# Two stages of a three-layer kernel without the barrier between them: the last head pair's projection steps alternate with the recurrence's first preparations

## The chip, the cores and the metric

The kernel runs on one core of one Trainium2 chip. The metric is the device time of one launch in microseconds (us). The kernel before took 2460.35 us, the median of three runs (2456.99 to 2462.3). Its engines are TensorE (PE: matmuls, and PEld, its weight loads), VectorE (DVE), ScalarE (ACT), GpSimd (POOL) and SyncE (SP). POOL and SP also issue transfers, each on a queue of its own, which it feeds in its program order.

## What is computed

Three layers on 512 tokens of 1024 channels (with 256 context tokens in the first two): an RWKV-7 mixer that scans in both directions, a differential attention, and a third block of mixed attentions. Only the first layer matters here. It makes projections of all 768 tokens, mixes neighbouring tokens, forms per-token decays, and then runs a delta-rule recurrence for 16 heads of 64 channels in two directions:

```python
proj = (h @ w_in).astype(jnp.float32)
mixed = centred_token_shift(...)                       # r, k, v and two low-rank inputs
w_raw = w0 + einsum("btdr,drc->btdc", tanh(lw), w2)
decay = exp(-exp(-softplus(-w_raw) - 0.5))
a = sigmoid(a0 + einsum("btdr,drc->btdc", la, a2))
kk = heads(k * k_k); kk = kk * rsqrt(sum(kk * kk) + 1e-12)
kd = k * (1 + (a - 1) * k_a)
def step(S, inp):
    sa = einsum("bhvk,bhk->bhv", S, kk_t)
    S = S * w_t - sa[..., None] * (kk_t * a_t) + v_t[..., None] * k_t
    return S, einsum("bhvk,bhk->bhv", S, r_t)
```

## The kernel before, in words

Each engine has one program, written out by hand; engines meet through semaphores only. An engine works strictly in its program order. Where two or more strands are to run beside each other, each is a generator that yields between steps, and `pace` (L124) merges the strands of one engine: it always takes the strand whose share of done steps is lowest, so the order is fixed when the program is built.

**Stage one, `Mix` (L629).** The 16 heads are handled as 8 pairs (`gp`, 128 channels each). For a pair, `project` makes four products (weights `wa` by activations `hT`, L259 to L261), and `post` makes what the recurrence needs, in an array `s9` of nine rows: decays (L796 on PE, L808 on ACT, a scan at L916 on DVE), a reciprocal root (L318 on PE, L324 and L326 on ACT, L330 to L352 on DVE), a second low-rank product in two halves (L835 on PE, L878 and L885 on ACT), and a run of elementwise products on DVE (L940 to L964). At its end `pool_post` has POOL store `s9` to a scratch array in DRAM with six transfers (L986), and `pool_bonus` stores two more rows, the bonus and the gate (L993). `together` (L995) runs `project(gp+1)` beside `post(gp)`; `post(7)` has no projection left and runs alone. POOL then waits until all stores have landed (L1100 to L1102).

**The barrier (L356).** PE, DVE, ACT and POOL each drain and count up one semaphore; all five, SP too, wait until it is full. `Scan` lays its arrays over those of `Mix`, so nothing of the second stage may start before.

**Stage two, `Scan` (L1118).** The recurrence goes over 24 units; a unit is a tile of 128 tokens of two pairs in each direction (unit u uses pairs 2(u//6) and 2(u//6)+1). For a unit:

- `sp_fetch` (L1211): eight transfers on SP's queue, `bkv` (L1222) and `ARI` (L1224) in turn, read the stored rows back;
- `prepare`: six steps. PE transposes (L1253) and ACT copies (L1299); PE transposes (L1258, L1260) and ACT copies `vax` (L1302); PE products (L1267) and a masked DVE copy to `NK` (L1328); PE products (L1275) and a masked DVE copy to `BK` (L1333). The masks lie in `rc`, which SP loads at L1736. For odd u from 1 to 11 a row of the next layer's modulation is worked in (64 matmuls, L536), and for even u from 2 to 12 it is turned (L626, L543);
- `invert`: 16 steps, a chain between PE (L1404 to L1463), ACT (L1476 to L1494) and DVE (`E1` at L1509, then five masked copies to `Y` at L1520);
- `chain`: two steps that carry the state (PE L1567 and L1572, DVE L1586), and for pairs that are complete a `readout`.

`together` of `Scan` (L1706) first runs `prepare(0)` alone, then the first eight steps of unit 0's inverse beside `prepare(1)`, then unit 0's other eight steps, the first eight of unit 1 and `prepare(2)` side by side, and then one round for each unit. POOL first clears or fills `NK`, `ARI`, `E1`, `Y` and `BK` (L1766 to L1771).

Of the kernel before, what the change touches and what calls it, by code (L numbers as in the profile page):

```python
# [47 lines left out]
def constants():  # L48
# [61 lines left out]
    "w_raw0 w_raw1 w_raw2 w_hi w_lo prod evac_a evac_v bar tables "  # L110
    "pad_zero omu_made mix_sum mix_own mix_done "
    "kk_raw kk_sq kk_unit la_mm a_sig kd_fac kd_made bonus_v bonus_mm bonus_out st_out0 st_out1 bg_out0 bg_out1 "
# [11 lines left out]
def pace(*gens):  # L124
    left = [[0, n, g] for g, n in gens]
    while left:
        x = min(left, key=lambda x: (x[0] + 1) / x[1])
        x[0] += 1
        try:
            next(x[2])  # L130
        except StopIteration:
            left.remove(x)

# [17 lines left out]
class Place:  # L151

    def __init__(self, nc, ctx, T):
# [11 lines left out]
        self.pcA = self.sb(ctx, "pcA", [8, 24])  # L165
        self.ident, self.ones, self.blk = self.C("ident"), self.C("ones"), self.C("blk")
# [187 lines left out]


def barrier(K):  # L356

    K.at["bar"] += 4
    v = K.at["bar"]

    def meet(e, works=True):
        if works:
            e.drain().then_inc(K.s.bar, 1)
        e.wait_ge(K.s.bar, v)
    return meet
# [262 lines left out]

class Mix:  # L629


    def __init__(self, K, c):
        self.K, T = K, K.T
        self.hT = (K.sb(c, "hTh", [8, NT], F32R), K.sb(c, "hTl", [8, NT], F32R))
# [12 lines left out]
        self.lw2 = K.sb(c, "lw2", [2, 1024])  # L647
        self.tl, self.la = K.sb(c, "tl", [NT]), K.sb(c, "la", [NT])
        self.omu = K.sb(c, "omu", [2, 26])
# [3 lines left out]
        self.s9 = [K.sb(c, f"s9{i}", [9, NT]) for i in range(2)]  # L653
        self.kb = [K.sb(c, f"km{i}", [NT]) for i in range(2)]
        self.gbuf = [K.sb(c, f"gbuf{i}", [2, NT]) for i in range(2)]
        self.sqb = K.sb(c, "sqb", [3, NT])
        self.omka = K.sb(c, "omka", [8])

        self.wp, self.er = K.sb(c, "wp", [2, 780]), K.sb(c, "er", [2, 780])
        self.keep = K.sb(c, "keep", [780])  # L660
# [238 lines left out]
    def dve_post(self, e, gp):  # L899
# [14 lines left out]
        for d in range(2):  # L914
# [21 lines left out]
        yield  # L936
        for d in range(2):
# [28 lines left out]
    def pool_post(self, e, gp):  # L966
        K, s, u = self.K, self.K.s, gp % 2
        S9 = self.s9[u]
# [13 lines left out]
        yield  # L982
        e.wait_ge(s.prd_v, 8 * gp + 8)
# [3 lines left out]
        yield  # L987
# [7 lines left out]
    def together(self, project, post, bonus=lambda gp: None):  # L995
# [4 lines left out]
        run(post(7))  # L1000
# [15 lines left out]
    def pe(self, e):  # L1016
# [11 lines left out]
        for c in (4, 5):  # L1028
# [3 lines left out]
                      lambda gp: self.pe_bonus(e, gp))  # L1032

    def act(self, e):
# [20 lines left out]
        self.together(lambda gp: self.act_project(e, gp), lambda gp: self.act_post(e, gp))  # L1055

    def dve(self, e):
# [10 lines left out]
        for c in (4, 5):  # L1068
# [10 lines left out]
                      lambda gp: self.dve_bonus(e, gp))  # L1079

    def pool(self, e):
# [10 lines left out]
        for d in range(2):  # L1092
# [6 lines left out]
                      lambda gp: self.pool_bonus(e, gp))  # L1099
        for u in range(2):  # L1100
            e.wait_ge(self.st_out[u], 384)
            e.wait_ge(self.bg_out[u], 64)  # L1102
# [15 lines left out]
class Scan:  # L1118
# [5 lines left out]
    def __init__(self, K, c):  # L1124
# [3 lines left out]
        self.room = K.sb(c, "room", [2936])  # L1128
        self.bkv = K.sb(c, "bkv", [2, 2, 3, 2, 2, 64])
        self.mod = Tiled(K, 1, K.sb(c, "wm1", [4, 8, 128]), K.sb(c, "mrow1", [128]))  # L1130
# [4 lines left out]
        self.E1, self.D1 = K.sb(c, "E1", [4, 2, 64]), K.sb(c, "D1", [4, 2, 64])  # L1135
        self.Y = K.sb(c, "Y", [5, 2, 256])
        self.DE = K.sb(c, "DE", [2, 2, 2, 512])
        self.E6 = K.sb(c, "E6", [2, 256])
        self.Z = K.sb(c, "Z", [2, 512])
        self.V = K.sb(c, "V", [2, 2, 256])  # L1140
        self.vax = K.sb(c, "vax", [3, 2, 4, 2, 64])
        self.QG = K.sb(c, "QG", [2, 2, 2, 4, 64])
        self.gap = K.sb(c, "gap", [1280])
        self.S = K.sb(c, "S", [2, 4, 64])
        self.oTs = K.sb(c, "oT", [2, 2, NT])
        self.bgl = K.sb(c, "bgl", [2, NT])
        self.ros = K.sb(c, "ro", [3, NT])
# [63 lines left out]
    def sp_fetch(self, e, u):  # L1211
        K, s, w, g, i = self.K, self.K.s, u % 2, u // 6, 2 * (u % 4)
        if u >= 2:
# [27 lines left out]
    def pe_prepare(self, e, u):  # L1241
# [7 lines left out]
        self.free(e, i)  # L1249
        self.fetched(e, u)  # L1250
# [28 lines left out]
        if u in range(1, 12, 2):  # L1279
            self.free(e, i + 4)  # L1280
            self.mod.pe_row(e, u // 2, ps[:, 0, 256:384])
        yield
        if u in range(1, 12, 2):
            self.mod.row_out(e, u // 2)
# [7 lines left out]
    def act_prepare(self, e, u):  # L1292
# [7 lines left out]
        yield  # L1300
        e.wait_ge(s.pp_mm, i + 2)
# [4 lines left out]
        if u in range(1, 12, 2):  # L1306
            if u > 1:

                e.wait_ge(s.pp_mm, self.turn_use[u - 1] + 1)
            self.mod.act_row(e, u // 2, ps[:, 0, 256:384])  # L1310
# [3 lines left out]
    def dve_prepare(self, e, u):  # L1314
        s, ps, w, i = self.K.s, self.K.psum, u % 3, self.pp_use[u]
        if self.turn(u) is not None:
            e.wait_ge(s.pp_mm, self.turn_use[u] + 1)
            self.mod.dve_out(e, self.turn(u), ps[:, 0, 0:8])
            if u == 12:
# [3 lines left out]
        if u == 0:  # L1323
            e.wait_ge(s.s_zero, 5)
# [15 lines left out]
    def pool_prepare(self, e, u):  # L1340
        for z in range(6):
# [55 lines left out]
    def pe_invert(self, e, u):  # L1397
# [3 lines left out]
        if u >= 2:  # L1401
            e.wait_ge(*self.iv_at(u - 2, v=8))
        for c, j in TILES:
# [49 lines left out]
        if u:  # L1453

            e.wait_ge(s.ch_s, 2 * u)
            e.wait_ge(s.ch_o, u)
# [1753 lines left out]
```

## Time and profile before

| | us |
|---|---|
| median of the runs before | 2460.35 (2456.99 to 2462.3) |
| the profiled execution, whole | 2467.71 |
| its span, first to last instruction | 2465.9 |
| busy: PE / PEld / DVE / ACT / POOL | 2071.1 / 1585.2 / 1325.5 / 1119.8 / 681.7 |

All times of the rows are microseconds from the start of the profiled execution's span. Its 7.4 us over the median are taken as spread over the run; differences within it are carried over to the median as they are. A row of the timeline gives an instruction's start, its duration, the engine, the line and what it writes and reads; a bracket tells how long the engine had been idle and what released it. The granted clock is 1.00 where TensorE runs at 2.4 GHz and 0.50 where it runs at 1.2 GHz.

### The profile page before, as it was taken

The page shows a single profiled execution, that of the slowest core. Times are in us where ns is not written, and L with a number is a line of the kernel's source. Part 1 is how long each engine was busy: PE and PEld are TensorE (multiplying, and loading weights), DVE is VectorE, ACT ScalarE, POOL GpSimd, SP SyncE. Part 2 cuts the span into 40 slices and gives each one's busy share as a digit, 9 for nine tenths or more (in the row PEclk, how much of TensorE's full clock was granted, in tenths as well). Part 3 has the DMA queues.
Part 4 walks back from the last instruction along what each step waited for, and adds up shares of the span by engine and source line. Part 5 has one row for each costly group of instructions (what it writes and reads, how often), then busy time and mean ns, then how long its engine had stood idle before and what let it go on. Part 6 is the DMA issues. An engine that isn't in the chain of part 4 may idle for free.

```text
span 2465.9 us, 56685 instructions
## 1 busy us (share of the span) xinstructions
PE 2071.1 (84%) x24540; PEld 1585.2 (64%) x24540; DVE 1325.5 (54%) x2205; ACT 1119.8 (45%) x1861; POOL 681.7 (28%) x407
## 2 busy tenths in 40 slices
PE   5899999178888888787979999987898888898888
PEld 3777777167666766665767666655666665666666
DVE  2268788334344445444166666672456752466752
ACT  4367676233333333333255454552455553455552
POOL 1243443300011011023332222223434332443432
PEclk8999999589889999998999999988999998999998
DMA  7224453743432232313321111112222211222122
GB/s 289 70 88 154 134 171 91 220 115 102 114 97 67 69 77 53 80 42 146 90 90 56 52 56 52 43 35 94 68 78 72 74 60 63 74 83 71 61 69 69
DMA packets 156153, 221.33 MB, mean 90 GB/s; under 512 B 84481, under 2 KB 109313, under 8 KB 155137
## 3 DMA queue, kind: packets, MB, share of 16 engines
q1 hardware_dynamic: 144800, 174.45, 22.8%
q0 software_dynamic: 9952, 40.11, 5.4%
q8 instruction: 194, 3.18, 0.5%
q10 hardware_dynamic: 1152, 3.15, 0.3%
q14 instruction: 55, 0.44, 0.1%
HBM read 164.98 MB, written 42.21 MB: 84 GB/s over the span
## 4 chain that ended last, share of the span: by engine, by line
PE 40%; DVE 12%; ACT 8%; issue 6%; POOL 2%; DMA 1%; DVEq 0%; ACTq 0%; POOLq 0%; SPq 0%
PE ps L259 6%; PE ps L261 6%; PE ps L260 6%; PE ps L2279 2%; PE ps L2816 2%; PE ps L2239 1%; PE ps L2793 1%; PE ps L1372 1%; ACT p L2299 1%; PE ps L398 1%; DVE Y L1520 1%; ACT wbh L239 1%; PE ps L1362 1%; DVE pc L2882 1%; DVE Rc L352 1%
## 5 line engine op out<-in xcount | busy, mean ns | idle before, releaser
L244 POOL TENSOR_TENSOR wbl<-wb,wbh 128x1024 fp32r<-128x1024 f32 x128 | 308.6, 2412 | 649.4 <-ACT wbh L239 645.6
L259 PE MATMUL ps<-hTh,wah 128*128 128x512 f32 (+1 forms) x512 | 180.5, 353 | 17.8 <-POOL wal L244 10.7
L1520 DVE COPY_PREDICATED Y<-rc,ps 128x512 f32<-128x512 int32 x120 | 85.1, 730 | 198.0 <-ACT DE L1484 136.9
L259 PE MATMUL ps<-hT2h,wbh 128*128 128x512 f32 x416 | 180.0, 433 | 12.2 <-POOL wbl L244 12.2
L260 PE MATMUL ps<-hTl,wah 128*128 128x512 f32 (+1 forms) x512 | 174.9, 342 | 0.0
L261 PE MATMUL ps<-hTh,wal 128*128 128x512 f32 (+1 forms) x512 | 174.7, 341 | 0.0
L259 PE MATMUL ps<-hT1h,wbh 128*128 128x512 f32 (+1 forms) x432 | 168.0, 389 | 3.1 <-POOL hT1l L2420 3.1
L239 ACT ACTIVATE wbh<-wb 128x1024 fp32r<-128x1024 f32 x128 | 134.6, 1052 | 68.8 <-PE ps L1958 43.4
L261 PE MATMUL ps<-hT2h,wbl 128*128 128x512 f32 x416 | 164.5, 396 | 0.0
L260 PE MATMUL ps<-hT2l,wbh 128*128 128x512 f32 x416 | 163.7, 393 | 0.0
L346 POOL TENSOR_TENSOR ro<-ro 128x256 f32<-128x256 f32 (+1 forms) x12 | 11.9, 994 | 548.4 <-DVE ro L330 548.4
L261 PE MATMUL ps<-hT1h,wbl 128*128 128x512 f32 (+1 forms) x432 | 156.4, 362 | 0.0
L260 PE MATMUL ps<-hT1l,wbh 128*128 128x512 f32 (+1 forms) x432 | 156.1, 361 | 0.0
L244 POOL TENSOR_TENSOR wal<-wa,wah 128x1024 fp32r<-128x1024 f32 x34 | 103.2, 3036 | 180.9 <-ACT wah L239 180.9
L259 PEld LDWEIGHTS ps<-hTh,wah 128*128 128x128 f32 x512 | 99.7, 195 | 42.2 <-issue 17.9
L1481 ACT ACTIVATE DE<-ps 128x512 f32<-128x512 f32 x96 | 57.1, 595 | 127.6 <-PE ps L1394 127.1
L1484 ACT ACTIVATE DE<-ps 128x512 f32<-128x512 f32 x96 | 57.3, 597 | 114.0 <-PE ps L1372 112.9
L260 PEld LDWEIGHTS ps<-hTl,wah 128*128 128x128 f32 x512 | 99.7, 195 | 11.0 <-issue 1.4
L261 PEld LDWEIGHTS ps<-hTh,wal 128*128 128x128 f32 x512 | 99.6, 195 | 10.6
L2299 ACT ACTIVATE p<-ps,st,rqa 128x768 f32<-128x768 f32 x64 | 63.5, 992 | 91.9 <-DVE st L2343 90.9
L259 PEld LDWEIGHTS ps<-hT2h,wbh 128*128 128x128 f32 x416 | 78.9, 190 | 40.6 <-POOL wbl L244 15.9
L259 PEld LDWEIGHTS ps<-hT1h,wbh 128*128 128x128 f32 x432 | 81.6, 189 | 28.0 <-issue 10.5
(402 smaller groups left out, 5351.5 us busy)
## 6 DMA issues: line engine op xcount, KB each, us to landing
wb<-in_w_in SPq DMA_DIRECT2D x56, 512.0 KB, 3.5
s_str_dram<-s POOLq DMA_DIRECT2D x48, 576.0 KB, 8.8
wm<-in_ada SPq DMA_DIRECT2D x48, 512.0 KB, 6.0
bkv<-s_str_dram SPq DMA_DIRECT2D x96, 192.0 KB, 3.1
wa<-in_rw_in SPq DMA_DIRECT2D x34, 512.0 KB, 4.2
wb<-in_da_in SPq DMA_DIRECT2D x32, 512.0 KB, 3.5
ARI<-s_str_dram SPq DMA_DIRECT2D x96, 128.0 KB, 3.2
wb<-in_w_out SPq DMA_DIRECT2D x16, 512.0 KB, 3.5
```

Source lines behind the costliest of these rows:

```text
L239: e.activation(self.hi[:, n % 2], self.raw[:, n % 3], ACT.Copy).then_inc(self.K.s.w_hi, 1)
L244: e.tensor_tensor(self.lo[:, n % 2], self.raw[:, n % 3], self.hi[:, n % 2].bitcast(F32), ALU.subtract).then_inc(self.K.s.w_lo, 1)
L259: e.matmul(z, wh[:, k, :], hi[:, k, a:b], start=k == 0, stop=False)
L260: e.matmul(z, wh[:, k, :], lo[:, k, a:b], start=False, stop=False)
L261: m = e.matmul(z, wl[:, k, :], hi[:, k, a:b], start=False, stop=k == 7)
L352: e.scalar_tensor_tensor(out=r, in0=M, scalar=1.5, in1=r, op0=ALU.subtract, op1=ALU.mult, reverse0=True).then_inc(self.r, 1)
L1481: e.activation(self.DE[:, u % 2, 1 - l % 2, :, 0:256], banks[:, :, 0:256], ACT.Copy).then_inc(a, 1)
L1484: e.activation(self.DE[:, u % 2, 1 - l % 2, :, 256:512], banks[:, :, 256:512], ACT.Copy).then_inc(a, 1)
L1520: e.copy_predicated(self.Y[:, l - 1], twice(self.mY[l - 1]), banks[:, :, 0:256]).then_inc(v, 1)
L2279: m = e.matmul(psum[:, 3, :], v[:, n, :], self.aT[b][:, n, :], start=n == 0, stop=n == 5)
L2299: e.activation(self.p[cc][z % 3][:, :], psum[:, 4 + 2 * cc:6 + 2 * cc, :].rearrange("p a n -> p (a n)")[:, 0:768], ACT.Exp, scale=self.rq[ ...
L2816: m = e.matmul(psum[64 * j:64 * j + 64, 6, q0:512], v[:, y, 64 * j:64 * j + 64], self.aT[(2 * P + j) % 3][:, y, q0:512], start=y == 0, sto ...
```

## The change

The barrier and its four drains go. The two stages' arrays are laid out anew, so that an array of `Scan` lies over one of `Mix` that is read no more at that time; what is left of such overlaps is guarded by single waits (on all products, on stores that have landed, on steps of the last pair).

In program order on PE, ACT, DVE and POOL, the steps of `post(7)` after the first two now alternate, 8 shares to 20, with `fill`: `prepare(0)`, and then the first eight steps of unit 0's inverse beside `prepare(1)`. `bonus(7)` follows, then the third part of `Scan.together`, from where on the order is as before.

The six transfers that store pair 6 move from POOL's queue (end of `post(6)`) to SP's, behind unit 0's fetch and the load of `rc` and ahead of unit 1's fetch. SP begins as soon as all products are made. `rc` is loaded behind unit 0's fetch, no longer ahead of it. In `post(7)` POOL stores at the end, as before. The modulation's rows move by two units: rows at odd u from 3 to 13, turned at even u from 4 to 14, their loads accordingly. POOL's clears become part of `prepare(0)`. The diff, cut to what the text speaks of:

```diff
     def together(self, project, post, bonus, fill):
         run(project(0))
         for gp in range(7):
             pace((post(gp), 8), (project(gp + 1), 12))
-        run(post(7))
+        last = post(7)
+        run(some(last, 2))
+        pace((last, 8), (fill, 20))
         bonus(7)
...
+        if gp == 7:
+            yield
+            yield
+        if gp != 6:
+            self.store(e, gp)
+        yield
+
+    def store(self, e, gp):
+        s = self.K.s
         e.wait_ge(s.prd_v, 8 * gp + 8)
         e.wait_ge(s.mix_done, 5 + 3 * gp)
         for n in range(6):
-            e.dma_start(K.T["str"][gp, n], S9[:, :, 128 * n:128 * n + 128]).then_inc(self.st_out[u], 16)
+            e.dma_start(self.K.T["str"][gp, n], self.s9[gp % 2][:, :, 128 * n:128 * n + 128]).then_inc(
+                s.st_sp if gp == 6 else self.st_out[gp % 2], 16)
...
+    def fill(self, prepare, first):
+        yield from prepare(0)
+        yield from paced((some(first, 8), 8), (prepare(1), 6))
...
-        inverts = {}
+        inverts = {0: first}
-        run(prepared(0))
-        pace(inverse(0, 8), (prepared(1), 6))
         pace(inverse(0, 8), inverse(1, 8), (prepared(2), 6))
...
     def sp(self, e):
-        e.dma_start(self.rc[:, :], K.T["rc"]).then_inc(K.s.tables, 16)
+        e.wait_ge(s.prod, self.mix.W.used(33))
         for u in range(24):
             self.sp_fetch(e, u)
+            if u == 0:
+                e.dma_start(self.rc[:, :], K.T["rc"]).then_inc(s.tables, 16)
+                self.mix.store(e, 6)
+            if u == 2:
+                e.wait_ge(s.la_mm, 32)
             for q in self.chunks(u):
                 self.mod.load(e, q)
...
     def pool_prepare(self, e, u):
+        if u == 0:
+            e.wait_ge(s.prod, self.mix.W.used(33))
+            e.memset(self.NK[:, :, :, :], 0.0).then_inc(s.s_zero, 1)
+            e.memset(self.BK[:, :, 0:2], 0.0).then_inc(s.s_zero, 1)
+            yield
+            e.wait_ge(s.tables, 32)
+            e.wait_ge(s.mix_done, 26)
+            e.tensor_copy(self.ARI[:, 8]...).then_inc(s.s_zero, 1)
+            e.tensor_copy(self.E1...).then_inc(s.s_zero, 1)
+            for z in range(4):
+                yield
+            e.wait_ge(s.st_sp, 96)
+            e.tensor_copy(self.Y...).then_inc(s.s_zero, 1)
...
     def act_prepare(self, e, u):
+        if u == 1:
+            e.wait_ge(s.st_sp, 96)          # ahead of the vax copy
     def act_invert(self, e, u):
+        if u == 0:
+            e.wait_ge(s.st_sp, 96)          # ahead of the first DE copy
+            e.wait_ge(self.mix.bg_out[0], 64)
     def pe_invert(self, e, u):
+        if u == 1:
+            e.wait_ge(s.bonus_out, 16)
     def turn(u):
-        return u // 2 - 1 if u in range(2, 13, 2) else None
+        return u // 2 - 2 if u in range(4, 15, 2) else None
     def chunks(u):
-        return range(2 * u, 2 * u + 2) if u < 12 else ()
+        return range(2 * u - 4, 2 * u - 2) if 2 <= u < 14 else ()
     def dve_output(self, e, u):
+            if u == 0:
+                e.wait_ge(self.mix.st_out[1], 384)
```

## Rows read from the trace of the kernel before

**Rows 1.** Page, the span in 40 slices: PE busy, clock granted (tenths).

```profile
PE   5899999178888888787979999987898888898888
PEclk8999999589889999998999999988999998999998
```

**Rows 2.** Stretches around the barrier: length; busy time by engine; clock; DMA share; GB/s.

```profile
456.00:474.00 18.00, 0.00 (x0) 0.00 (x0) 0.36 (x1) 0.00 (x0) 6.25 (x7) 0.50 0.83 240
474.00:486.00 12.00, 0.00 (x0) 0.00 (x0) 0.27 (x1) 0.00 (x0) 5.74 (x4) 0.50 0.89 276
486.00:498.00 12.00, 8.07 (x116) 6.73 (x120) 1.41 (x2) 2.05 (x2) 2.89 (x2) 0.50 0.77 220
```

**Rows 3.** Waits from 424 to 520: who for whom, total, times, longest.

```profile
PE ps L1253 <- DMA ARI<-s_str_dram: 32.9, 1, 32.9
...
DVE S L1756 <- POOLq L363: 18.7, 1, 18.7
```

**Rows 4.** Timeline of the last pair's steps, some of its rows.

```profile
424.24 1.13 PE L796 MATMUL ps<-tl,lw 64*128 64x512 f32 x4
...
436.72 1.01 DVE L330 TENSOR_SCALAR sqb<-ps 128x256 f32<-128x256 f32 x2
...
437.79 2.08 PE L835 MATMUL ps<-la,lw 64*128 64x512 f32 x4 [6.08 <-DVE sqb L330]
...
441.92 1.22 PE L835 MATMUL ps<-la,lw 64*128 64x256 f32 x4 [2.05 <-ACT s L878]
...
444.74 0.96 DVE L940 TENSOR_TENSOR s<-s,km 128x768 f32<-128x768 f32 x1 [0.76 <-ACT s L885]
...
455.35 1.01 DVE L896 TENSOR_TENSOR gbuf<-ps,s 128x256 f32<-128x256 f32 x2
455.73 5.95 POOL L986 DMA_DIRECT2D s_str_dram<-s  x6 [15.94 <-DVE s L964]
```

**Rows 5.** Timeline behind the barrier, some of its rows.

```profile
474.96 0.33 SPq L1736 DMA_DIRECT2D rc<-in_rc  x1
...
486.13 1.94 PE L1253 MATMUL ps<-con,bkv 128*128 128x128 f32 x8 [32.93 <-DMA ARI<-s_str_dram]
...
491.25 1.02 ACT L1302 ACTIVATE vax<-ps 128x1024 f32<-128x1024 f32 x1 [2.06 <-PE ps L1260]
...
497.88 1.29 DVE L1333 COPY_PREDICATED BK<-rc,ps 128x1024 f32<-128x1024 int32 x1 [2.11 <-PE ps L1275]
...
499.22 1.12 PE L1253 MATMUL ps<-con,bkv 128*128 128x128 f32 x4 [0.56 <-DVE BK L1333]
...
510.17 1.93 PE L536 MATMUL ps<-wm,s 128*2 128x128 f32 x64 [0.63 <-DVE BK L1333]
...
518.45 0.72 DVE L1520 COPY_PREDICATED Y<-rc,ps 128x512 f32<-128x512 int32 x1 [3.66 <-ACT DE L1484]
```

**Rows 6.** Transfers issued from 380 to 520: KB each, median us to landing.

```profile
s_str_dram<-s POOLq DMA_DIRECT2D x18, 576.0 KB, 8.8
...
bkv<-s_str_dram SPq DMA_DIRECT2D x16, 192.0 KB, 3.6
s_bg_dram<-gbuf POOLq DMA_DIRECT2D x3, 768.0 KB, 13.1
ARI<-s_str_dram SPq DMA_DIRECT2D x16, 128.0 KB, 3.9
rc<-in_rc SPq DMA_DIRECT2D x1, 1184.0 KB, 5.2
```

**Rows 7.** Timeline of DVE: the first state step of units 1 to 4.

```profile
573.45 0.42 DVE L1586 TENSOR_TENSOR S<-ps,pcA 128x256 f32<-128x256 f32 x1 [3.49 <-PE ps L1572]
...
597.48 0.42 DVE L1586 TENSOR_TENSOR S<-ps,pcA 128x256 f32<-128x256 f32 x1 [1.84 <-PE ps L1572]
...
627.72 0.42 DVE L1586 TENSOR_TENSOR S<-ps,pcA 128x256 f32<-128x256 f32 x1 [5.29 <-PE ps L1572]
...
650.84 0.42 DVE L1586 TENSOR_TENSOR S<-ps,pcA 128x256 f32<-128x256 f32 x1 [1.84 <-PE ps L1572]
```

More of the change, by code:

```diff
@@ L132, in pace @@
             left.remove(x)
+            continue
+        yield
+def pace(*gens):
+    for _ in paced(*gens):
+        pass
 def run(gen):
@@ L993, in pool_bonus, with together @@
         e.dma_start(K.T["bg"][gp], self.gbuf[u][:, :, :]).then_inc(self.bg_out[u], 16)
-    def together(self, project, post, bonus=lambda gp: None):
+    def together(self, project, post, bonus, fill):
         run(project(0))
@@ L1014, in sp, with pe @@
             self.W.load(e, n)
-    def pe(self, e):
+    def pe(self, e, fill):
         K, s = self.K, self.K.s
@@ L1098, in pool @@
         self.together(lambda gp: self.pool_project(e, gp), lambda gp: self.pool_post(e, gp),
[L1099 to L1102, printed above, removed]
+                      lambda gp: self.pool_bonus(e, gp), fill)
 FWD, BWD = (0, 1, 2, 3, 4, 5), (1, 0, 5, 4, 3, 2)
@@ L1456, in pe_invert @@
             e.wait_ge(s.ch_o, u)
+        else:
+            e.wait_ge(s.sg_sig, 32)
         for d, c in QUADS:
@@ L1703, in sp_bg, with together @@
             e.wait_ge(s.ro_p, 2 * gp)
+        else:
+            e.wait_ge(self.mix.st_out[1], 384)
+        e.wait_ge(self.mix.bg_out[gp % 2], 16 * (gp // 2 + 1))
         e.dma_start(self.bgl[:, :, :], self.K.T["bg"][gp]).then_inc(s.bg_in0, 16)
-    def together(self, prepare, invert, chain, readout):
+    def fill(self, prepare, first):
+        yield from prepare(0)
+        yield from paced((some(first, 8), 8), (prepare(1), 6))
+    def together(self, first, prepare, invert, chain, readout):
         def prepared(u):
@@ L1773, in pool @@
+    def pool(self, e, first):
+        self.together(first, lambda u: self.pool_prepare(e, u), lambda u: self.none_invert(e, u),
                       lambda u: self.none_chain(e, u), lambda gp: self.pool_readout(e, gp))
@@ L3096, in _ @@
         def _(e):
-            mix.pool(e)
-            to_scan(e)
-            scan.pool(e)
+            first = scan.none_invert(e, 0)
+            mix.pool(e, scan.fill(lambda u: scan.pool_prepare(e, u), first))
+            scan.pool(e, first)
             mid.pool(e)
@@ L3105, in _ @@
         def _(e):
-            mix.act(e)
-            to_scan(e)
-            scan.act(e)
+            first = scan.act_invert(e, 0)
+            mix.act(e, scan.fill(lambda u: scan.act_prepare(e, u), first))
+            scan.act(e, first)
             mid.act(e)
@@ L3114, in _ @@
         def _(e):
-            mix.dve(e)
-            to_scan(e)
-            scan.dve(e)
+            first = scan.dve_invert(e, 0)
+            mix.dve(e, scan.fill(lambda u: scan.dve_prepare(e, u), first))
+            scan.dve(e, first)
             mid.dve(e)
@@ L3123, in _ @@
         def _(e):
-            mix.pe(e)
-            to_scan(e)
-            scan.pe(e)
+            first = scan.pe_invert(e, 0)
+            mix.pe(e, scan.fill(lambda u: scan.pe_prepare(e, u), first))
+            scan.pe(e, first)
             mid.pe(e)
```

158 lines of the change are left out of this document (86 added, 72 removed).

## The prediction

> **What bounds the kernel now.** I read the 40 slices first: PE is busy at 0.8 or more nearly everywhere except around slice 7, where it falls to 1, and the granted clock falls to its lower level with it [rows 1]. The cut by stretches shows what lies there. From 456 to 474 no engine computes (POOL's 6.25 us are issues of transfers) while the DMA engines are busy at 0.83; from 474 to 486 only POOL's clears run, DMA at 0.89; then PE comes back at 1.2 GHz (0.50) [rows 2]. The waits name both holes: DVE stands 18.7 us until POOL lets the barrier go, and PE stands 32.9 us until unit 0's last array lands [rows 3]. So the stage is a chain: last product over at 424.24; pair 7's steps to 456.36 (455.35 + 1.01) [rows 4]; its stores land and the barrier opens, SP's first issue at 474.96; unit 0 landed at 486.13; preparation and the first half of the inverse, up to the fourth mask copy of unit 0 at 518.45 [rows 5]. I call that last point the **join**: from there both kernels run the same order, save the modulation rows. The change is worth what it takes off the join, and at most 94 us (518.45 - 424.24) are in question.
>
> **The change, part by part.** *Removed:* the wait for pair 7's stores and the barrier (456.36 to 474.96, 18.6 us), and the fetch behind it (to 486.13, 11.2 us): 29.8 us in which nothing but transfers ran [rows 4, 5]. The stores still happen. Pair 7's are issued in 5.95 us [rows 4] when DVE is done, and land up to 13.1 us later [rows 6]; their first reader in time is the guard ahead of unit 0's output copy, which lies between the first state steps of units 0 and 1, so no sooner than about a round (24 us) ahead of 573.45 [rows 7], 31 us behind the join. Hidden, with some 12 us to spare. The new places of the arrays change no instruction's shape: nothing.
>
> *Unit 0's fetch* now starts at 424.3, when the products end. Before, it and `rc`, 1280 + 1184 KB (eight transfers, four of each size), took 11.2 us from issue to use [rows 5, 6]. At 276 GB/s [rows 2] `rc` is 4.4 us of that, so 6.8 us without it; from above, 4.8 us for its bytes plus one landing of 3.9 us [rows 6], 8.7. I take 432.
>
> *Preparation 0* took from 486.13 to the end of its second mask copy at 499.17, 13.0 us with PE at 1.2 GHz [rows 2, 5]; I leave it at that clock, since PE has little to do here, so it ends at 445.0. Its steps stand ahead of pair 7's in every program. ACT's two copies stand ahead of the pair's root: `vax` ends 6.1 us in (492.27 - 486.13), at 438.1, and the root's logarithms and powers follow. DVE's two mask copies stand ahead of its part of the root, which began at 436.72 [rows 4] and now begins at 445.0. PE's first half of the low-rank product follows DVE's first step by 1.07 us and takes 2.08 [rows 4]: over at 448.2, 8.3 us later than before. POOL's copies wait for `rc`, with pair 6's bonus store queued behind; `Y`'s copy waits for pair 6's store, with the decay copies and pair 7's store behind it. Neither is asked for before unit 1's steps, so I count nothing; without that cover it is the lateness of `rc`, 5.2 us [rows 6].
>
> *Unit 1's fetch* is where the new order bites. PE's second half of the low-rank product (L835, 441.92 before [rows 4]) stands behind unit 1's first transposes. On SP's queue unit 1 stands behind unit 0, `rc` and now pair 6's six stores of 576 KB: 1280 + 1184 + 3456 + 1280 KB, and 768 KB of pair 6's bonus come in on POOL's queue [rows 6]; 7968 KB are 29.6 us at 276 GB/s and 34.0 at 240 [rows 2], so 454 to 458 from 424.3. I take 455, near the rate of the stretch in which SP's queue ran. A store from SP's queue has no row; POOL's stores are its nearest.
> That transfers of SP's queue come in order is seen once: `rc`, issued first, was landed and in use while PE still waited for unit 0 [rows 2, 5]. The Trainium skill ("DMA: Bandwidth & Descriptors", Queues, rings and completion order) says the same of one ring, and that the DMA engines take turns between queues; that speaks against moving the store to the queue of the fetch that is awaited. By it unit 1 lands at 455 as in my sum; if a queue's transfers overtook each other it would be there by 448, the join at 475 and the time at 2423.
>
> *Pair 7's tail.* From 455 PE makes unit 1's transposes (1.94), half as many for the inverse (1.0) and the low-rank half (1.22), all at 1.2 GHz [rows 4, 5]: over at 459.2 against 443.14. From there the tail took 13.2 us, to 456.36, nearly all on DVE without a gap [rows 4]. Between its products now stand three mask copies of the inverse (0.72) and two of unit 1's preparation (1.29): 4.7 us [rows 5]. The three of the inverse each wait for PE and ACT, the way the one at the join waited 3.66 us [rows 5]; DVE can't run ahead to its products meanwhile. Between 0 and 3 x 3.66, I take 5 us, as part of each wait falls beside products that run over. The join: 459.2 + 13.2 + 4.7 + 5 = 482.1, with 477 and 488 as ends. **Gain 36.4 us.**
>
> *The modulation rows.* Row and turn of units 1 and 2 leave the stretch ahead of the join, one pair (13 and 14) comes into a later round. The sum above already leaves out the row's 1.93 us (510.17 [rows 5]). Between the first state steps a round with a row took 30.24 us (597.48 to 627.72), its neighbours 24.03 and 23.12 [rows 7]: 6.2 to 7.1 us dearer, 1.93 if only the matmuls count. I take 6.5.
>
> **Sum:** 36.4 - 6.5 = 29.9 us. From the profiled execution's 2467.71 that is 2437.8; carried to the median of the runs, 7.4 below it, 2460.35 - 29.9 = 2430.
>
> **The rivals.** *It overlaps fully.* If unit 1 arrives early and the mask copies never wait, DVE bounds the stretch: 456.36 plus four copies at 1.29 and four at 0.72, the join at 464.4, gain 54.0 - 6.5, time **2413**. For it: DVE alone is busy in most of the tail. Against: PE and ACT are in order too, and the order puts a step that awaits a transfer ahead of the pair's critical one.
>
> *It does not overlap, only the hole goes.* Every strand waits at each crossing, so that tail and fill cost as if one after the other: 456.36 + 32.3 (486.13 to 518.45) = 488.7, gain 29.8 - 6.5 = 23.3, time **2437**. For it: PE was at 1.2 GHz with sparse work [rows 2] and the new order keeps its work sparse for longer.
> The Trainium skill ("TensorE: Matmul & The Clock Gate", HAM oscillation) says that bursts of matmuls parted by waits for transfers each begin at the lower clock again. By it PE is at 0.50 from about 435 to past the join, and this rival is what it gives; the trace has 0.50 from 456 to 498 with waits of that kind. If the clock came back at 470 the time would be my forecast or a little under.
>
> *Not what it says.* The steps alternate in the program, but unit 1 lands so late that the second half of the pair runs where the fill used to. The gain is used up when unit 1 lands at 484.8 (27.1 us, 482.1 - 455, ahead of 518.45 - 6.5): between 480 and 490 there is no difference, **2460**.
>
> *Slower.* The place is SP's queue: pair 6's store is new to it, and unit 1's fetch, then the modulation's, stand behind. If the six stores run one at a time at the 8.8 us that each took on POOL's queue [rows 6], they take 52.8 us; behind unit 0 (8 us) and `rc` (5.2) they end at 490, unit 1 is there at 499 (8.7), the join is at 526, and with the rows' 6.5 the time is **2474**. It decides from a landing at 490. Against it: POOL issued six in 5.95 us, and they and the bonus went out together at 240 GB/s [rows 2, 4].
>
> **How the numbers follow.** A measurement of this kernel can tell about 0.2%, 5 us, from no change. Chances: the forecast 0.57; full overlap 0.15; no overlap 0.20; not what it says 0.04; slower 0.04. The likeliest is the forecast, 2430. Its own ends are the waits (477 to 488), the landing (454 to 458) and the row (1.9 to 7.1): about 2422 to 2439. The range takes in full overlap at its lower end and a no-overlap case with 7 us more at its upper, 2412 to 2444. Faster has the first three cases, 0.92; the same 0.04; slower 0.04.
>
> **What would show it.** In the profile after: no engine-wide hole; unit 0's first transposes at about 432; the first low-rank half over at about 448, released by DVE's root; unit 1's transposes released by a transfer at about 455 and the second low-rank half right behind; DVE's last products over at about 481 and the join at 482; one more round of about 30 us. Wrong would be: unit 1 there before 448, or the tail held by something else (pair 6's store awaited by ACT, `rc` by DVE or POOL); a clock that is back before 455; or a later stage that changes its length.

## The result and the profile after

The changed kernel took **2432.77 us** (median of four runs, 2426.26 to 2437.8) against 2461.32 for the kernel before, run beside it: a ratio of 0.9868, 95% interval 0.9844 to 0.9892. The prediction was 2430. The profiled execution of after took 2437.8, its span 2436.0; that is 29.9 us under the profiled execution of before.

The page's slices of after, the same two rows as [rows 1]: PE busy and granted clock.

```profile
PE   4899999578887878877899999978899888899878
PEclk8999999899999999988999999989999988999998
```

The slice with 1 has become a 5, and the clock's 5 an 8. Now that stretch cut by what happens in it (length; busy time of PE, PEld, DVE, ACT, POOL; clock; DMA share; GB/s), as in [rows 2]:

```profile
424.00:434.00 10.00, 6.40 (x26) 2.98 (x25) 7.55 (x10) 5.63 (x8) 5.25 (x2) 1.00 0.80 206
434.00:460.00 26.00, 10.96 (x136) 7.48 (x135) 15.66 (x17) 12.47 (x16) 5.65 (x6) 0.61 1.01 283
460.00:480.00 20.00, 13.16 (x348) 9.64 (x345) 16.19 (x20) 7.47 (x12) 0.76 (x1) 0.91 0.59 178
480.00:490.66 10.66, 9.57 (x282) 7.98 (x282) 4.16 (x6) 5.84 (x8) 5.72 (x7) 1.00 0.91 245
490.66:494.23 3.57, 0.00 (x2) 0.00 (x1) 0.00 (x0) 0.01 (x1) 0.00 (x0) 1.00 0.99 293
```

There is no stretch of 30 us any more in which only transfers run. From 434 to 460 the DMA engines are full (283 GB/s) while the engines work beside them. A new hole is the last row: 3.57 us in which practically no engine computes.

Some rows of the timeline of after, the landmarks of [rows 4, 5] in their new places (start, duration, engine, line, operation; in brackets the idle time before it and what ended it):

```profile
425.12 0.39 SPq L1241 DMA_DIRECT2D bkv<-s_str_dram  x1
430.17 15.48 SPq L1001 DMA_DIRECT2D s_str_dram<-s  x6
433.49 1.06 PE L1274 MATMUL ps<-con,bkv 128*128 128x128 f32 x8 [1.04 <-DMA ARI<-s_str_dram]
442.62 1.34 DVE L1359 COPY_PREDICATED BK<-rc,ps 128x1024 f32<-128x1024 int32 x1 [2.11 <-PE ps L1296]
444.92 2.08 PE L838 MATMUL ps<-la,lw 64*128 64x512 f32 x4 [1.51 <-DVE sqb L338]
449.92 2.97 POOL L1382 COPY Y<-rc 128x2560 f32<-128x2560 f32 x1 [10.61 <-DMA s_str_dram<-s]
456.71 1.94 PE L1274 MATMUL ps<-con,bkv 128*128 128x128 f32 x8 [9.71 <-DMA ARI<-s_str_dram]
459.43 1.08 PE L838 MATMUL ps<-la,lw 64*128 64x256 f32 x4
461.46 0.69 PE L1416 MATMUL ps<-D,NK 64*64 64x64 f32 x32
462.23 0.73 DVE L1578 COPY_PREDICATED Y<-rc,ps 128x512 f32<-128x512 int32 x1 [8.53 <-PE ps L1416]
478.86 1.02 DVE L899 TENSOR_TENSOR gbuf<-ps,s 128x256 f32<-128x256 f32 x2
480.06 0.68 DVE L1578 COPY_PREDICATED Y<-rc,ps 128x512 f32<-128x512 int32 x1
490.09 0.57 PE L1416 MATMUL ps<-DE,NK 64*64 64x64 f32 x22
494.23 0.49 PE L1416 MATMUL ps<-DE,NK 64*64 64x64 f32 x9 [3.57 <-issue]
509.88 0.42 DVE L1648 TENSOR_TENSOR S<-ps,pcA 128x256 f32<-128x256 f32 x1 [1.84 <-PE ps L1634]
```

Unit 0 is in use at 433.49, preparation 0 ends at 443.96 (442.62 + 1.34), the first low-rank half at 447.0. Then PE stands 9.71 us for unit 1, until 456.71. The second half ends at 460.5 and the **join** (L1578 is L1520 of before) is at 480.06: 38.4 us ahead of the 518.45 of [rows 5]. At unit 0's first state step the lead is 36.6 (546.48 in before, 509.88 here); the hole of 3.57 us lies between. At the last state step it is 37.4 (1143.06 against 1105.66), at the end of the span 29.9.

### The profile page after: what moved, and what is told of

The parts are those of the page before. It is cut to its first block, busy times and chain, and to the rows that moved or that the text cites. A ratio compares the mean times of both kernels' runs of the same rounds, so it can differ in the third digit from the quotient of the medians.

```text
span 2436.0 us, 56698 instructions
## 1 busy us (share of the span) xinstructions
PE 2072.6 (85%) x24540; PEld 1589.1 (65%) x24540; DVE 1322.3 (54%) x2205; ACT 1118.9 (46%) x1861; POOL 676.8 (28%) x401
## 3 DMA queue, kind: packets, MB, share of 16 engines
q8 instruction: 194, 3.18, 0.6%
## 4 chain that ended last, share of the span: by engine, by line
PE 55%; DVE 18%; ACT 11%; issue 9%; POOL 4%; DMA 2%; SPq 1%; ACTq 0%; DVEq 0%; POOLq 0%
PE ps L267 8%; PE ps L269 7%; PE ps L268 7%; PE ps L1416 2%; DVE Y L1578 2%; PE ps L1406 2%; PE ps L1438 2%; PE ps L2342 2%; PE ps L394 2%; PE ps L2879 2%; PE ps L2302 1%; PE ps L2856 1%; ACT p L2362 1%; DVE pc L2945 1%; ACT wbh L247 1%
## 5 line engine op out<-in xcount | busy, mean ns | idle before, releaser
L1578 DVE COPY_PREDICATED Y<-rc,ps 128x512 f32<-128x512 int32 x120 | 85.1, 730 | 198.6 <-ACT DE L1535 130.6
```

Source lines behind the costliest of these rows:

```text
L1578: e.copy_predicated(self.Y[:, l - 1], twice(self.mY[l - 1]), banks[:, :, 0:256]).then_inc(v, 1)
```

## The experiments

All runs stand in one table. "Unit 1" is PE's first transpose of unit 1 (one stretch of time with the low-rank half), "first copy" and "join" are the first and the fourth mask copy of unit 0 to `Y`, "stop" is PE's longest hole between the join and the state step for which the profile names no wait (none: no such hole over 1 us), "state step" is unit 0's first. Each ratio is to runs of the kernel before on the same chip.

| run | median us | ratio, 95% interval | unit 1 | first copy | join | stop | state step |
|---|---|---|---|---|---|---|---|
| before | 2460.35 | | | 503.72 | 518.45 | none | 546.48 |
| after | 2432.77 | 0.9868 (0.9844 to 0.9892) | 456.71 | 462.23 | 480.06 | 3.57 | 509.88 |
| a1_again | 2432.72 | 0.9865 (0.9846 to 0.9884) | 457.32 | 462.53 | 480.36 | 3.62 | 510.10 |
| a2_after | 2438.05 | 0.9878 (0.9855 to 0.9900) | 457.51 | 463.04 | 480.87 | 3.60 | 510.71 |
| e1_serial | 2441.77 | 0.9899 (0.9880 to 0.9917) | 473.51 | 477.92 | 491.99 | none | 517.74 |
| e2_store_twice | 2443.78 | 0.9904 (0.9885 to 0.9923) | 468.57 | 474.72 | 492.08 | 3.54 | 521.22 |
| e3_fetch1_first | 2429.36 | 0.9855 (0.9831 to 0.9879) | 444.53 | 458.40 | 477.18 | 3.41 | 506.91 |
| e3_again | 2431.60 | 0.9867 (0.9845 to 0.9889) | 446.18 | 460.26 | 478.82 | 3.55 | 508.62 |
| e5_rows_only | 2462.39 | 0.9986 (0.9969 to 1.0002) | | 502.56 | 519.29 | none | 544.82 |
| e6_pair_ahead | 2434.24 | 0.9868 (0.9842 to 0.9894) | 457.02 | 462.53 | 482.56 | 1.79 | 509.18 |
| e7_both | 2429.73 | 0.9862 (0.9831 to 0.9893) | 449.52 | 460.63 | 481.94 | 1.65 | 508.18 |
| e8_pool_store | 2434.13 | 0.9872 (0.9846 to 0.9898) | 457.93 | 463.08 | 480.92 | 3.62 | 510.60 |
| e9_late_store7 | 2426.40 | 0.9852 (0.9828 to 0.9876) | 446.44 | 460.46 | 479.47 | none | 505.27 |
| e10_late_store7_again | 2426.93 | 0.9847 (0.9826 to 0.9869) | 448.97 | 460.18 | 479.23 | 1.84 | 506.04 |

The medians of one and the same kernel (after, a1_again, a2_after) differ by up to 5.3 us, so small differences are read from the landmarks first. My theory behind the prediction had two halves: the alternation of the pair with the fill hides part of the tail, and the queue ahead of unit 1 sets how much.

### The changed kernel again (a1_again, a2_after)

> The changed kernel once more, beside the kernels that it is compared with, for its spread. 2425 to 2438 us; the fourth mask copy of unit 0 (the join) at 480, give or take 1.

> The changed kernel beside the version of the next run on the same chip. Expected: join at 480 to 481, first state step of unit 0 at 510, PE's stop of 3.5 us between them, time 2428 to 2436.

Measured 2432.72 with the join at 480.36, and 2438.05 with the join at 480.87. What is told of this stretch repeats within 0.8 us.

### The pair first, then the fill (e1_serial)

```diff
-        pace((last, 8), (fill, 20))
+        run(last)
         bonus(7)
+        run(fill)
```

> The changed kernel with its barrier gone and its arrays laid out anew, but without the alternation: on every engine pair 7's steps run to their end, then preparation 0, the half inverse and preparation 1. Theory: the removed hole is most of the gain, the overlap some 8 us of it. Pair 7 ends at about 457 as before the change, all transfers have landed by then, and the 32.3 us of the kernel before without the row's 1.9 follow: the join at 487 to 488, the time 7 to 8 us above the changed kernel, about 2440. Rival: the alternation is the gain, and without it the time goes back to 2450 or more. Rival: the alternation gives nothing, as its steps wait for each other, and the time stays within 2 us of the changed kernel.

Measured 2441.77, 9.0 above a1_again, join at 491.99. All of the change but the alternation is worth about 25 us, the alternation some 9 more (ratios 0.9899 and 0.9865; the intervals meet only at their ends, 0.9880 and 0.9884). The join is later than expected, because POOL's clears stand behind pair 7's store in this order:

```profile
462.23 3.80 POOL L1372 MEMSET NK<- 128x3072 f32 x1
...
468.72 1.31 DVE L1355 COPY_PREDICATED NK<-rc,ps 128x1024 f32<-128x1024 int32 x1 [11.19 <-POOL BK L1373]
...
477.92 0.72 DVE L1579 COPY_PREDICATED Y<-rc,ps 128x512 f32<-128x512 int32 x1 [3.84 <-PE ps L1417]
...
491.99 0.74 DVE L1579 COPY_PREDICATED Y<-rc,ps 128x512 f32<-128x512 int32 x1 [4.21 <-ACT DE L1536]
```

DVE waits 11.19 us for the clears. So the 9 us include this wait and are not the price of the order of PE, ACT and DVE alone.

### Pair 6's store twice (e2_store_twice)

```diff
                 self.mix.store(e, 6)
+                for n in range(6):
+                    e.dma_start(K.T["dup"][n], self.mix.s9[0][...]).then_inc(s.st_sp, 16)
...
-            e.wait_ge(s.st_sp, 96)
+            e.wait_ge(s.st_sp, 192)
```

> The changed kernel with pair 6's six stores issued a second time on SP's queue, to a scratch array that nobody reads, behind the first six and ahead of unit 1's fetch; the waits for pair 6's store wait for both. Theory: unit 1's landing holds the second low-rank half of pair 7 and with it the join, one for one. 3456 KB more are 13 to 15 us: unit 1 in use at 470 to 472, the join at 493 to 495, the time 13 to 15 us above the changed kernel. Rival: DVE's steps of the tail set the join and the fetch has slack: join at 480 to 484.

```profile
468.57 1.94 PE L1274 MATMUL ps<-con,bkv 128*128 128x128 f32 x8 [23.07 <-DMA ARI<-s_str_dram]
...
492.08 0.68 DVE L1578 COPY_PREDICATED Y<-rc,ps 128x512 f32<-128x512 int32 x1
```

Against a1_again unit 1 comes 11.25 us later, the join 11.7 and the time 11.1. What stands ahead of unit 1 goes one to one into the time. The last two lines of the edit stand for four such waits, but these do not come last: the doubled store lets POOL's copy of `Y` go at 463.20, and the first mask copy, at 474.72, is released by PE (L1416, behind unit 1's transposes). The shift was over-estimated (13 to 15): the second 3456 KB took 11.65 us to issue, where the first took 16.20 in this run.

### Unit 1's fetch ahead of pair 6's store (e3_fetch1_first, e3_again)

```diff
+            if u == 1:
                 self.mix.store(e, 6)
```

> The changed kernel with unit 1's fetch issued on SP's queue ahead of pair 6's stores, nothing else moved. Theory: unit 1 is there by 443, the second low-rank half comes at about 450 behind the mask copy of the inverse instead of 459, and what is late next is pair 6's store, landed some 5 us later than now at about 455: POOL's copy to Y at 455 to 458 and the first mask copy to Y behind it. Join at 474 to 477, time 3 to 6 us under the changed kernel. Rival: the tail on DVE holds the join, no change (480). Rival: the guards on pair 6's store held it all along, and the join moves later by the 5 us to 485.

Measured 2429.36, 3.4 under a1_again on the same chip, join at 477.18.

> The kernel with unit 1's fetch ahead of pair 6's store once more, as the measure for the next one. Its join came at 477.18 and unit 0's first state step 29.73 us later, with PE standing 3.41 us in the middle of one group of 32 products (22 before the stop, 9 and 1 behind it) with no wait that the profile names. Expected: the same stop within 0.3 us, the join at 477 to 478, time 2425 to 2433.

The repetition has 2431.60, the join at 478.82 and the stop at 3.55. The rows are those of the first run:

```profile
444.53 1.06 PE L1274 MATMUL ps<-con,bkv 128*128 128x128 f32 x8
...
455.98 2.32 POOL L1382 COPY Y<-rc 128x2560 f32<-128x2560 f32 x1 [17.05 <-DMA s_str_dram<-s]
...
458.40 0.73 DVE L1578 COPY_PREDICATED Y<-rc,ps 128x512 f32<-128x512 int32 x1 [8.35 <-POOL Y L1382]
```

PE no longer waits for unit 1 at all, 12.8 us earlier than in a1_again, and the join gains 3.2. What is next late is the store itself: POOL may copy the unit matrices over `Y` only when pair 6 has landed, and DVE waits 8.35 us for that copy. The two transfers share the DMA engines, which were full from 434 to 460 in after (283 GB/s).

### Pair 6's store on POOL's queue (e8_pool_store)

```diff
-        if gp != 6:
-            self.store(e, gp)
+        self.store(e, gp)
...
-                self.mix.store(e, 6)
```

> The changed kernel with pair 6's six stores on POOL's queue at the end of that pair's steps, as in the kernel before, in place of SP's queue. Theory (two queues share the transfer engines, and what stands ahead of unit 1 on its own queue is only unit 0 and rc): unit 1 is in use at 443 to 448 in place of 457; POOL's clears and copies come about 6 us later by the issue of the stores (5.95 us before), which delays unit 0's masked copies by 1 to 3 us; join at 475 to 478, time 2 to 5 us under the changed kernel. Rival (bytes bound all queues together): unit 0 itself is slowed by the stores beside it and is in use at 437 to 441 in place of 433.5, so that the first half of the inverse starts later; join at 480 to 484, time within 3 us or above. Slower: POOL's issues hold the clears past 445 and the masked copies with them; join at 486 or later, time 5 us or more above.

The theory fell. Unit 1 is in use at 457.93, as late as with the store ahead of it on its own queue; unit 0 is not slowed (433.81). SP's timeline, then the queues' packets from 428 to 462 in this kernel (queue: packets, MB, share):

```profile
432.96 14.64 SPq L1242 DMA_DIRECT2D ARI<-s_str_dram  x1
...
457.93 1.94 PE L1273 MATMUL ps<-con,bkv 128*128 128x128 f32 x8 [8.45 <-DMA ARI<-s_str_dram]
```

```profile
q1 hardware_dynamic: 11681, 4.79, 56.2%
q0 software_dynamic: 1104, 4.33, 36.5%
```

SP stands 14.64 us in the issue of one transfer of unit 1 while POOL's stores go out. The packets of POOL's queue hold 3.9 KB on the mean (4.33 MB / 1104), those of SP's 0.41 KB. The Trainium skill ("DMA: Bandwidth & Descriptors", Queues, rings and completion order) says that a DMA engine takes turns between queues packet by packet. The trace agrees in kind: from 433 to 448, while SP stands in that issue, POOL's queue moves 3.60 MB in 964 packets and SP's 1.43 MB in 1512. So here a second queue did not help the fetch that is awaited; only fewer bytes ahead of it did (e3), and more bytes made it later (e2).

### The pair's second half ahead of unit 1 (e6_pair_ahead), and both (e7_both)

```diff
-        pace((last, 8), (fill, 20))
+        pace((last, 8), (fill, 16))
```

> The changed kernel with the shares of the last pair's steps and the fill at 8 to 16 in place of 8 to 20, so that on PE the pair's second low-rank half stands ahead of unit 1's transposes, and the other steps of the pair come a little earlier on every engine. Theory: what holds the join in after is the order, a step that awaits unit 1's transfers ahead of the pair's critical one. Then the second half is made at about 449 (460.5 in after) with unit 1's fetch still at 456 to 457, the pair's tail ends 9 to 12 us earlier, and the join comes at 474 to 477 in place of 480: the four mask copies then wait on unit 1's preparation and not on the tail. Time 3 to 6 us under the changed kernel's (2432.7 in the last comparison). Rival: the tail and the mask copies share DVE in any case, so that what the pair gains the mask copies lose; join at 479 to 481, time within 2 us. Rival on the other side: the pair's steps, being earlier, hold unit 0's own preparation or inverse back; join at 483 or later, time 3 us or more above.

The second low-rank half is made at 449.34, ten us earlier than in after, and the time is that of after (2434.24).

```profile
449.34 0.70 PE L838 MATMUL ps<-la,lw 64*128 64x256 f32 x4 [0.76 <-ACT s L881]
457.02 1.94 PE L1274 MATMUL ps<-con,bkv 128*128 128x128 f32 x8 [6.98 <-DMA ARI<-s_str_dram]
...
461.77 0.69 PE L1416 MATMUL ps<-D,NK 64*64 64x64 f32 x32
...
462.53 0.72 DVE L1578 COPY_PREDICATED Y<-rc,ps 128x512 f32<-128x512 int32 x1 [6.49 <-PE ps L1416]
...
482.56 0.73 DVE L1578 COPY_PREDICATED Y<-rc,ps 128x512 f32<-128x512 int32 x1 [1.68 <-ACT DE L1535]
```

So it is not through the pair that unit 1's transposes hold the join. Unit 0's own inverse (L1416) stands behind them too, and it releases the first mask copy, at 462.53 as before.

> The changed kernel with both: unit 1's fetch ahead of pair 6's store on SP's queue, and the shares 8 to 16. Unit 1 is in use at about 444 to 445 as in the run with the fetch first, the pair's second half at about 446 to 449. What is next late by the traces so far: pair 6's store, which POOL's copy of the fifth array awaits (455.98 there, and with it the first mask copy at 458.4), then four mask copies that took 14 to 15 us one behind the other in the kernel before and in the run without alternation. Theory: join at 472 to 475, time 5 to 9 us under the changed kernel. Rival: the two edits remove the same wait (PE's for unit 1), so together they bring no more than the fetch first alone: join at 476 to 478, time 2 to 4 us under the changed kernel.

Here unit 1 is early and the pair is ahead, and the join is still at 481.94, above the 477.18 to 478.82 of the fetch first alone. That fell as well:

```profile
460.63 0.72 DVE L1578 COPY_PREDICATED Y<-rc,ps 128x512 f32<-128x512 int32 x1 [7.11 <-POOL Y L1382]
...
476.33 2.93 PE L849 MATMUL ps<-sqb,con 128*128 128x256 f32 x4
...
481.94 0.75 DVE L1578 COPY_PREDICATED Y<-rc,ps 128x512 f32<-128x512 int32 x1 [1.68 <-ACT DE L1535]
```

From the first copy to the join it takes 21.3 us, in e6 20.0, where the shares 8 to 20 take 17.4 (e2) to 19.1 (e10). With 8 to 16 the bonus product (L849, 2.93 us) and DVE's two pieces of the gate come one by one ahead of the last copy: between the first copy and the join DVE stands 5.4 us in e6 and 6.6 in e7, for PE above all, against 1.6 in after, and from 475.1 to 482.0 in e6 the granted clock is 0.51. The table thus splits the join into two terms: the first copy, which waits for the later of unit 1's transposes and pair 6's landed store, and, with 8 to 20, 17 to 19 us behind it in which DVE works through four copies and the tail with 1.1 to 2.8 us of gaps.

### The modulation's rows alone (e5_rows_only)

```diff
-        return u // 2 - 1 if u in range(2, 13, 2) else None
+        return u // 2 - 2 if u in range(4, 15, 2) else None
...
-        return range(2 * u, 2 * u + 2) if u < 12 else ()
+        return range(2 * u - 4, 2 * u - 2) if 2 <= u < 14 else ()
...
-        if u in range(1, 12, 2):
+        if u in range(3, 14, 2):
...
```

> The kernel before, barrier and all, with one part of the change alone: the modulation's rows at odd units 3 to 13 in place of 1 to 11, turned at even units 4 to 14, their loads two units later. Theory of the prediction, corrected by the trace of after: ahead of unit 0's first state step (546.48 before) the row's matmuls (1.93 us) go, so that step comes 1 to 3 us earlier; the round that has a row only now (unit 10's, 23.15 us before, 25.61 in after) becomes about 2.5 us longer; the other rounds stay within 1 us or trade a little among each other. Sum -1 to +1 us: no difference. The prediction's own price (6.5 us for the round, with the row's 1.93 taken out of the start already) would give +4 to +5 us. Third: if the short rounds 2 and 4 of after (27.59 and 25.85 against 30.24 and 30.97) come from the move of the rows and not from the rest of the change, they are short here too and the time falls by 2 to 5 us.

Ratio 0.9986 (0.9969 to 1.0002): about 3.5 us faster, or nothing; the 4 to 5 us slower of the prediction's own price are outside the interval. Unit 0's first state step is 1.66 us earlier. The round that has a row only now (unit 10's) takes 25.63 against 23.15 us, 2.5 more. Rounds 2 and 4, which have a row in both kernels, take 26.64 and 26.49 against 30.24 and 30.97. Rows of the kernel before show what else is in these rounds (rounds 2 and 4 as stretches, as in [rows 2], then a stop of PE in round 2); the fourth line is round 2 of e5:

```profile
597.48:627.72 30.24, 24.91 (x751) 20.76 (x752) 10.49 (x15) 9.33 (x14) 0.00 (x0) 0.89 0.40 116
650.84:681.81 30.97, 25.65 (x751) 21.50 (x752) 10.59 (x15) 9.33 (x14) 0.00 (x0) 0.83 0.44 139
617.71 0.39 PE L1394 MATMUL ps<-Y,DE 64*64 64x64 f32 x10 [1.88 <-issue]
...
597.22:623.86 26.64, 21.48 (x751) 18.45 (x752) 10.51 (x16) 9.10 (x14) 0.00 (x0) 1.00 0.44 131
```

In round 2 PE stood 1.88 us without a wait that the profile names (2.19 us in round 4; in e5 1.39 us in round 2), and the granted clock of the two rounds is 0.89 and 0.83, in e5 1.00 in both; with as many matmuls (751) PE is busy 24.91 us in round 2 of before and 21.48 in e5. So the 6.2 to 7.1 us that the prediction read as the price of a row held such a stop and a stretch at the lower clock. That the move of the rows is what took them away is not shown: in after round 2 has 27.59 us at 0.94, round 4 25.85 at 1.00.

### Pair 7's store later (e9_late_store7, e10_late_store7_again)

To the fetch first, this adds one wait on POOL:

```diff
+        if gp == 7:
+            e.wait_ge(s.pp_v, 6)        # DVE's second masked copy of unit 2
         if gp != 6:
             self.store(e, gp)
```

> The same with one wait more: POOL issues pair 7's six stores only when DVE has made its second masked copy of unit 2 (about 490), where it issued them at 476 before. In the runs with the stop of PE, the stores had been issued 9 to 12 us before it and one instruction transfer stands in the trace about 1 us behind its beginning; in the three runs without it (stores issued at 457, 474.9 and 475.5, that point of the program reached 15 us or more later) there is none. Theory: PE stands for instructions whose transfer is held up behind the stores. Then the stop at that place is gone, unit 0's first state step comes 26 to 27 us behind the join in place of 29.7, and the time falls by 2 to 4 us, to about 2426, unless a like stop appears 10 us behind the new issue, about 500 to 505. Rival: the stop belongs to that point of the program and not to the stores; it stays, 29.7 us and the same time. Slower: the stores land too late for the guard ahead of unit 0's output copy (about 512), and DVE waits there; then the round of unit 0 grows from 28.3 to over 31 us and the time rises.

```profile
489.51 0.69 PE L1418 MATMUL ps<-DE,NK 64*64 64x64 f32 x31
...
493.22 5.92 POOL L1003 DMA_DIRECT2D s_str_dram<-s  x6 [32.59 <-DVE BK L1361]
...
505.27 0.42 DVE L1650 TENSOR_TENSOR S<-ps,pcA 128x256 f32<-128x256 f32 x1 [2.55 <-PE ps L1636]
```

The group of products that had a stop of 3.41 to 3.62 us in seven runs goes through in 0.69 us, in PE's same program. From the join to the state step it takes 25.8 us (505.27 - 479.47), against 29.8 in e3_again (508.62 - 478.82). So the stop of that place needs the stores. The time is 5.2 us under e3_again on the same chip, with runs that overlap (2418.85 to 2433.61 against 2424.56 to 2435.36).

> Unit 1's fetch first and pair 7's stores late, once more, against the changed kernel on the same chip. By the landmarks so far (join 477 to 479.5 against 480, first state step of unit 0 at 503.5 to 505.5 against 510) it is 4 to 6 us ahead where the recurrence begins; expected 3 to 6 us under the changed kernel's median. Rival: the later rounds give it back (unit 0's round took 31.9 us there against 29.5 to 29.9 in the changed kernel), so that 1 to 3 us are left, too few for this measurement.

Against the changed kernel on the same chip: 2426.93 and 2438.05. The nine runs of this version (e9, e10) have a median of 2426.4, the thirteen of the changed kernel 2434.0; the difference is 0.3%. The two intervals of the table overlap (0.9826 to 0.9869 and 0.9855 to 0.9900), so a gain is likely but its size is not settled. Part is given back at once: unit 0's round takes 31.9 and 32.0 us in it, against 29.5 to 30.0 in the changed kernel. And here a like stop does appear behind the new issue, as e9's expectation allowed: 1.84 us, up to 504.00, begun 9.6 us behind the issue at 492.53. In e9 PE stands only 0.39 us at that place.

```profile
504.00 0.33 PE L1440 MATMUL ps<-Y,DE 64*64 64x64 f32 x5 [1.84 <-issue]
```

## Why the prediction was right, point by point

**The hole and unit 0.** As said: no stretch with transfers alone, unit 0's transposes at 433.49 for 432, preparation 0 over at 443.96 for 445.0, the first low-rank half over at 447.0 for 448.2, released by DVE's root. Three small errors cancel: the products ended about 0.8 us later and the fetch took 8.4 us from issue to use (433.49 - 425.12), near the upper end of 8.7; and PE was still at its higher clock for the first transposes (1.06 us where [rows 5] have 1.94).

**Unit 1's fetch.** Forecast 455, measured 456.71, 457.32 and 457.51, inside the 454 to 458. It is the term that e2 and e3 move. The reason given was too narrow: e8 shows that the bytes ahead of it count on whichever queue they are. For the order on SP's own queue, the page of the Trainium skill that the prediction leaned on ("DMA: Bandwidth & Descriptors", Queues, rings and completion order) says that descriptors are taken in ring order, but that a later one may finish first. In the trace of after the transfers did land in order: the six stores from 438.84 to 449.86, unit 1 behind them. In e3 and its repetition, with unit 1 ahead of the store, the join is 1 to 3 us earlier than in after, so the one-to-one of e2 holds only until pair 6's landing is the later of the two.

**The tail.** The second half over at 460.5 for 459.2, the join at 480.06 for 482.1. The way there was partly wrong. The sum let the tail start at the second half; e6 puts that half ten us earlier and gains nothing, since the first mask copy waits for unit 0's inverse, which stands behind unit 1's transposes as well. The 5 us for copies that wait were too many: from 462.23 on DVE stands only 0.98 and 0.57 us. That the join is met within 2 us is therefore partly luck: the start was put 3.0 us too early (459.2 for 462.23), the waits 3.4 us too long.

**The clock.** The rival without overlap wanted 1.2 GHz past the join. The row from 434 to 460 has 0.61, the next one 0.91: the granted clock is 0.50 from 439.8 to 460.2, 1.00 behind it, with unit 1's transposes and the inverse in close order, and 0.50 once more from 473.9 to 477.3. The prediction said that a clock back at 470 would give its number or a little under; the join came 2.0 us under. By the rule of the Trainium skill that the prediction weighed ("TensorE: Matmul & The Clock Gate", HAM oscillation) the bursts would have stayed slow to the join; the trace has that only up to 460.2, and for 3.4 us from 473.9.

**The modulation's rows: the step that failed.** Put at 6.5 us lost, they measure 2.5 in the one round that is new and, with what leaves the start, 3.5 us gained or nothing (e5). The step took a round's difference from its neighbours for the price of the one thing I knew to be different in it; a stop of PE and a lower clock were in that difference too (0.89 and 0.83 against 1.00).

**What the sum did not have.** PE's stop of 3.57 us, and 7.5 us behind the recurrence. The prediction called pair 7's stores hidden because no reader comes soon; the stop shows that they were not (e9). The lead over before is 38.4 us at the join, 36.6 at the first state step, 37.4 at the last, 29.9 at the end. The code behind the last state step is the same in all kernels. In fourteen profiled executions it took 1322.8 to 1325.6 us in eight and 1328.0 to 1330.3 in six; before's is 1322.84, after's 1330.34. In both groups PE and DVE run as many instructions. The changed kernel itself is in both (1330.34 in after, 1328.04 in a1_again, 1324.96 in a2_after), so this loss is a spread that falls on some executions. The trace's clock records show where it lies: behind the last state step the granted clock is 0.50 for 119.5 to 126.3 us in the eight and for 129.7 to 136.5 us in the six (119.5 in before, 133.1 in after). Why some executions get more of it stays open, and so does whether it is chance that both profiles with the barrier (before, e5) are in the shorter group. The forecast's 29.9 equals the profiled difference by errors that cancel: +2.0 at the join, -1.8 to the first state step, +7.3 in the rounds (+0.8 where -6.5 was put), -7.5 behind.

**The rivals.** Full overlap (join at 464.4) fell with the first copy at 462.23: DVE had nothing to do from 453.7 on. No overlap (join at 488.7) is what e1 gives, 491.99, of which POOL's clears are a part. The slower one needed six stores one at a time, 52.8 us; they were issued in 15.48 and had landed by 449.92.

## What to carry to other kernels

When two stages are run into each other, list for every engine what stands behind the first instruction that waits for a transfer: all of it is late, not only the step that one has in mind. Order the transfers by when their first reader comes, count the bytes of all queues together, and ask of each store that is moved what it passes and when the last reader of its space comes. The price of a step is taken from a run that moves that step alone, or from its own instructions, not from the difference between two neighbouring rounds. When an engine stands and no wait is named, compare the place with the packets of its instruction queue, and the stretch with its granted clock.

## What was not expected of the hardware

PE can stand in the middle of a group of products with no wait in the profile. Behind the join it did so for 3.41 to 3.62 us in seven profiled runs (after, a1, a2, e2, both e3, e8), in each 11.4 us after POOL had begun to issue 3456 KB of stores, and the DMA share of that stretch of after is 0.99. In e6, e7 and e10 it stood 1.65 to 1.84 us, 13.4, 13.4 and 9.6 us after that issue. In e1, with the stores issued at 456.89, and in e9 there is no stop over 1 us there.

What PE waits for can be read from the traces. Counted in PE's instructions (matmuls, weight loads and those of its sequencer), every stop of over 1 us without a named wait between the join and the last state step, 107 in the fourteen traces and 8 of them in the kernel before, lies at the same place of a block of 256: counted from 0, the count leaves a remainder of 193 to 195. One instruction queue has packets of 16 KB each (194 of them, 3.18 MB, on the page of after), one for 257 of PE's 49828 instructions, and each of the 107 stops ends 2.2 to 2.9 us behind the start of such a packet. So PE stood for its next block of instructions. The Trainium skill ("Runtime: NRT & Kernel Launch", Instruction fetch mechanics) says that an engine's sequencer loads its instructions in blocks of 16 KB over a DMA queue of its own, and that this is mostly hidden. The trace agrees on the size; here it was not hidden. One pair shows the part of the stores: in e9 PE enters the block ahead of that place at 486.33 and the next packet starts at 487.28; in after, with the stores under way, it enters it at 486.92 and the packet starts only at 491.90, after PE has stopped at 490.66. What held the packet back at the other stops is not shown.

SP can be held in issuing: six stores took 15.48 us to issue from SP, 5.92 from POOL, and one fetch of 128 KB stood 14.64 us (e8).
